# Short output projections computed feature-major, and squares added by VectorE ahead of one sum product

## The diff under test

Five output projections (the MLA's, the stick-breaking mixer's and the NSA's with 8 weight tiles, and two cross attentions' with 4) are computed by a new `split_feature_rows`: the weight is stationary, hT's layout is written directly, two chunks of 256 tokens in each of banks 4 to 7, and in the last tile each bank is finished before the next is begun. VectorE adds each finished bank to hT; the copies to `tok` and the transposes are not made there. The long output projections (MLP, retention, PEER) stay as they were. Ahead of six sums of squares (x, the latents of the MLA, mem, hT ahead of both cross attentions and of the stick-breaking mixer), VectorE adds the chunks of squares together, and TensorE makes one product with the ones (two for the latents). The other sums, those of the MLP norms and the last one of the block, keep their eight products. `value_rows` now waits, bank by bank, for the residual that reads the bank.

```diff
--- before.py
+++ after.py
@@ -407,6 +407,7 @@
         final_normed = sem("final_normed")
         final_shaped = sem("final_shaped")
         h_squared = sem("h_squared")
+        squares_folded = sem("squares_folded")
         silu_ready = sem("silu_ready")
         ret_scored = sem("ret_scored")
         ret_decayed = sem("ret_decayed")
@@ -433,6 +434,7 @@
         dve_lifted = sem("dve_lifted")
         sums_turned = sem("sums_turned")
         bank_summed = sem("bank_summed")
+        pair_summed = sem("pair_summed")
         high_ready = sem("high_ready")
         low_ready = sem("low_ready")
         row_high = sem("row_high")
@@ -812,7 +814,7 @@
             units, operands, loads = Count(), Count(), [0] * RING
             panels = Count()
             items, outs, hidden = Count(), Count(), Count()
-            split, lifts, earlies, cuts = Count(), Count(), Count(), Count()
+            split, lifts, earlies, cuts, folds = Count(), Count(), Count(), Count(), Count()
 
             def slot_ready(dmas=1):
 
@@ -940,7 +942,14 @@
                         mm = nc.tensor.matmul(ps[:, to, 0:T], ones, sq[:, c, :], start=c == 0, stop=c == C - 1)
                 mm.then_inc(stats_done, 1)
 
-            def value_rows(first_bank, chunk_ready=None, beside=None, x_parts=(x_high, x_low)):
+            def folded_sums(chunks, to=7):
+
+                pe.wait_ge(squares_folded, folds.up())
+                for a, c in enumerate(chunks):
+                    mm = nc.tensor.matmul(ps[:, to, a * T:(a + 1) * T], ones, sq[:, c, :], start=True, stop=True)
+                mm.then_inc(stats_done, 1)
+
+            def value_rows(first_bank, chunk_ready=None, beside=None, x_parts=(x_high, x_low), bank_freed=None):
 
                 xh, xl = x_parts
 
@@ -953,6 +962,8 @@
                             pe.wait_ge(low_ready, split.n + k + 1)
                         for b in range(TB):
                             for half in range(2):
+                                if bank_freed and k == 0 and i == 0:
+                                    pe.wait_ge(*bank_freed(2 * b + half))
                                 mm = nc.tensor.matmul(ps[:, first_bank + 2 * b + half, :], x[:, k, b * P:(b + 1) * P],
                                                       w[:, k % 2, half * 512:(half + 1) * 512], start=k == 0 and i == 0,
                                                       stop=True, skip_group_check=True)
@@ -1028,6 +1039,48 @@
                 turn(CLOSING_ORDER[2])
                 turn(CLOSING_ORDER[3]).then_inc(sums_turned, 1)
 
+            def split_feature_rows(count, freed, order=range(4)):
+
+                n0, r0 = split.n, cuts.n
+
+                def high_part(f, xh, xl, w, start=False):
+                    dst = ps[:, 4 + f // 2, (f % 2) * T:(f % 2 + 1) * T]
+                    nc.tensor.matmul(dst, w[:, f * P:(f + 1) * P], xh, start=start, stop=True, skip_group_check=True)
+                    return nc.tensor.matmul(dst, w[:, f * P:(f + 1) * P], xl, start=False, stop=True, skip_group_check=True)
+
+                def low_part(f, xh, w):
+                    dst = ps[:, 4 + f // 2, (f % 2) * T:(f % 2 + 1) * T]
+                    return nc.tensor.matmul(dst, w[:, f * P:(f + 1) * P], xh, start=False, stop=True, skip_group_check=True)
+
+                for k in range(count):
+                    pe.wait_ge(high_ready, n0 + k + 1)
+                    pe.wait_ge(x_cut, r0 + k + 1)
+                    xh, xl = x_high[:, k % RING, :], x_low[:, k % RING, :]
+                    wh, wl = w_high[:, k % 2, :], w_low[:, k % 2, :]
+                    if k < count - 1:
+                        for f in range(C):
+                            if k == 0 and f % 2 == 0 and 4 + f // 2 in freed:
+                                pe.wait_ge(*freed[4 + f // 2])
+                            high_part(f, xh, xl, wh, start=k == 0 and f % 2 == 0)
+                        pe.wait_ge(low_ready, n0 + k + 1)
+                        for f in range(C):
+                            mm = low_part(f, xh, wl)
+                        mm.then_inc(panel_used, 1)
+                        continue
+                    for b in order:
+                        high_part(2 * b, xh, xl, wh)
+                        high_part(2 * b + 1, xh, xl, wh)
+                        if b == order[0]:
+                            pe.wait_ge(low_ready, n0 + k + 1)
+                        low_part(2 * b, xh, wl)
+                        mm = low_part(2 * b + 1, xh, wl)
+                        if b == order[-1]:
+                            mm.then_inc(panel_used, 1)
+                        else:
+                            mm.then_inc(pair_summed, 1)
+                split.up(count)
+                cuts.up(count)
+
             def masked(dst):
 
                 return nc.tensor.matmul(dst, ident_r[:, :], causal_r, start=False, stop=True, skip_group_check=True)
@@ -1111,16 +1164,6 @@
                 return body
 
 
-            def sums_of(event, src, parts):
-
-                for a, chunks in enumerate(parts):
-                    for c in chunks:
-                        if (c - chunks[0]) % 2 == 0:
-                            pe.wait_ge(event, 1 if len(parts) > 1 else (c - chunks[0]) // 2 + 1)
-                        mm = nc.tensor.matmul(ps[:, 7, a * T:(a + 1) * T], ones, src[:, c, :],
-                                              start=c == chunks[0], stop=c == chunks[-1])
-                mm.then_inc(stats_done, 1)
-
             pe.wait_ge(const_loaded, 16)
             wait_operand()
             for i in range(3):
@@ -1135,7 +1178,7 @@
                                               xn[:, c, :], start=c == 0, stop=c == C - 1)
                 mm.then_inc(unit_done, 1)
                 if i == 0:
-                    sums_of(x_squared, sq, [range(C)])
+                    folded_sums([0])
             wait_operand()
             for i in range(4):
                 s = slot_ready(4)
@@ -1152,8 +1195,8 @@
                                           start=c == 0, stop=c == QC - 1)
                 mm.then_inc(unit_done, 1)
                 if i == 0:
-                    sums_of(lat_squared, sq, [range(QC), range(QC, QC + KVC)])
-            sums_of(mem_squared, sq, [range(C, 2 * C)])
+                    folded_sums([0, QC])
+            folded_sums([C])
             pe.wait_ge(first_loaded, 16)
             all_taken()
             u = open_unit()
@@ -1205,20 +1248,20 @@
                 return mm
             pe.wait_ge(mask_ready, 2)
             attend_pairs(MLA_H // 2, 1, 1, mla_scores, mla_weigh)
-            split_token_rows(C, freed={7: (out_taken, outs.n)})
+            split_feature_rows(C, {7: (out_taken, outs.n)})
 
             def cross_and_mlp(l):
 
                 def beside(k):
-                    if k == 3:
-                        late_squares(2)
+                    if k == 5:
+                        folded_sums([0], 2)
                     if l == 0 and k == 5:
                         wait_operand()
                         for b in range(TB):
                             mm = nc.tensor.transpose(ps[:, 3, b * P:(b + 1) * P], mem_rstd[:, b * P:(b + 1) * P], ident)
                         mm.then_inc(factor_turned, 1)
                 pe.wait_ge(mem_split, (l + 1) * C)
-                value_rows(4, None, beside, (m_high, m_low))
+                value_rows(4, None, beside, (m_high, m_low), lambda b: (h_ready, EVENT[f"cross{l}"] * (C // 2) + b + 1))
                 pe.wait_ge(x_split, (EVENT[f"cross{l}"] + 1) * C)
                 assert units.n == UNITS[f"cross{l}"] and units.n % BANKS == 0
                 for q in range(2):
@@ -1251,8 +1294,8 @@
                                               start=kb == 0, stop=kb == 1)
                     return mm
                 attend(XA_H, 1, scores, turn_full, weigh)
-                split_token_rows(4, freed={7: (out_taken, outs.n)})
-                split_columns(FF // 2, late_squares)
+                split_feature_rows(4, {7: (out_taken, outs.n)})
+                split_columns(FF // 2, lambda: late_squares(4))
                 hidden.up(FF // 2)
                 split_token_rows(FF, lambda bank: (hidden_ready, hidden.n - FF // 2 + 1))
 
@@ -1260,8 +1303,8 @@
 
 
             def factor(k):
-                if k == 3:
-                    late_squares(0)
+                if k == 5:
+                    folded_sums([0], 0)
                 if k == 6:
                     wait_operand()
                     for b in range(TB):
@@ -1315,7 +1358,7 @@
                         mm = nc.tensor.matmul(ps[:, 6 + p, e * T + P:(e + 1) * T], VT[:, 1, cols],
                                               sb_keep[:, 4 + g, k * P:(k + 1) * P], start=False, stop=True, skip_group_check=True)
                     mm.then_inc(sb_out, 1)
-            split_token_rows(C, freed={6: (sb_lifted, 3), 7: (sb_lifted, 4)})
+            split_feature_rows(C, {6: (sb_lifted, 3), 7: (sb_lifted, 4)})
```

(110 more changed lines are left out.)

## The computation

```python
def rmsnorm(x, g):
    xf = x.astype(jnp.float32)
    y = xf * lax.rsqrt(jnp.mean(xf * xf, axis=-1, keepdims=True) + EPS)
    return (y * g.astype(jnp.float32)).astype(x.dtype)

def mla_mixer(h, cos, sin, w_dkv, g_q, g_kv, w_uq, w_ukv, w_o):
    lat = h @ w_dkv
    c_q = rmsnorm(lat[..., :MLA_Q_LORA], g_q)
    c_kv = rmsnorm(lat[..., MLA_Q_LORA:MLA_Q_LORA + MLA_KV_LORA], g_kv)
...
    return o.reshape(B, S, MLA_HEADS * MLA_V) @ w_o        # 1024 x 1024

def mem_cross_attn(h, m, w_q, w_kv, w_o):
...
    return o.reshape(B, S, MEM_HEADS * MEM_HEAD_DIM) @ w_o # 512 x 1024

def first_block(...):
    h = x
    for i in range(DEPTH):                                 # DEPTH = 2
        a = rmsnorm(h, norm_mix[i])
        h = h + (mla_mixer if i == 0 else stick_breaking_mixer)(a, ...)
        h = h + mem_cross_attn(rmsnorm(h, norm_cross[i]), rmsnorm(mem, norm_mem[i]), ...)
        h = h + sq_relu_mlp(rmsnorm(h, norm_mlp[i]), mlp_w_in[i], mlp_w_out[i])
    return rmsnorm(h, norm_final)
...
def nsa(...):
...
    return o @ w_o                                         # 1024 x 1024, then a layer norm of the sum
```

## Where the time went without the edit

| | us |
|---|---|
| time, median of 3 runs | 2866.96 (2866.87 to 2867.48) |
| profiled execution, its own time | 2867.59 |
| span of the profile | 2865.9 |
| TensorE busy | 2771.6 (97%) |
| VectorE busy | 1991.8 (69%) |
| ScalarE busy | 1439.5 (50%) |
| granted TensorE clock, mean | 0.989 |

### Profiler output for the unedited kernel

How to read it: one execution, slowest core, us unless ns; L and a number is a source line. 1 busy time by engine, 2 the same in 40 slices (tenths; PEclk the granted TensorE clock), 3 DMA queues, 4 the chain that set the end, 5 groups by cost and what they waited for, 6 DMA issues and landing times.

```text
span 2865.9 us, 51296 instructions
## 1 busy us (share of the span) xinstructions
PE 2771.6 (97%) x17444; PEld 2482.7 (87%) x17444; DVE 1991.8 (69%) x3738; ACT 1439.5 (50%) x2391; POOL 497.9 (17%) x390
## 2 busy tenths in 40 slices
PE   8999999999999899999999999999899999999998
PEld 6779888798799799999988888776899999988886
DVE  4567975689855759966866666527679858766666
ACT  2444554544554544557855455206445558655454
POOL 1000100011100000677700000000003777300000
PEclk9999999999999999999999999999999999999999
DMA  8649974499764455676556666540445765566663
GB/s 280 233 116 268 368 252 132 126 277 363 298 190 133 132 170 180 185 181 151 139 196 216 214 213 214 127 137 30 141 161 183 180 173 139 163 214 211 218 213 131
DMA packets 355208, 547.88 MB, mean 191 GB/s; under 512 B 71074, under 2 KB 251682, under 8 KB 354467
## 3 DMA queue, kind: packets, MB, share of 16 engines
q1 hardware_dynamic: 303618, 471.46, 51.7%
q0 software_dynamic: 51488, 75.11, 10.0%
HBM read 545.33 MB, written 15.84 MB: 196 GB/s over the span
## 4 chain that ended last, share of the span: by engine, by line
PE 92%; DVE 4%; DMA 2%; ACT 1%; issue 1%; SPq 0%; DVEq 0%; ACTq 0%
PE ps L1013 34%; PE ps L909 13%; PE ps L905 13%; PE ps L906 13%; PE ps L956 4%; PE ps L1369 2%; DMA tile_ring<-mlp_w_in 1%; PE ps L1480 1%; PE ps L983 1%; PE ps L1134 1%; PE ps L865 1%; PE ps L876 1%; PE ps L940 1%; PE ps L1507 1%; PE ps L1558 1%
## 5 line engine op out<-in xcount | busy, mean ns | idle before, releaser
L905 PE MATMUL ps<-x_high,w_high 128*128 128x256 f32 x3264 | 818.2, 288 | 20.4 <-DVE x_low L2871 11.0
L906 PE MATMUL ps<-x_low,w_high 128*128 128x256 f32 x3264 | 806.8, 284 | 0.0
L905 PEld LDWEIGHTS ps<-x_high,w_high 128*128 128x128 f32 x3264 | 630.5, 193 | 27.7 <-issue 13.8
L802 POOL DMA_INDIRECT by_key<-spare x256 | 428.8, 1675 | 1272.5 <-DVE spare L2946 1155.7
L906 PEld LDWEIGHTS ps<-x_low,w_high 128*128 128x128 f32 x3264 | 631.4, 193 | 0.3
L2343 DVE TENSOR_TENSOR w_low<-tile_ring,w_high 128x1024 fp32r<-128x1024 f32 x254 | 311.4, 1226 | 246.7 <-ACT w_high L1830 246.7
L909 PE MATMUL ps<-x_high,w_low 128*128 128x256 f32 x3264 | 461.3, 284 | 1.4 <-DVE w_low L3155 1.4
L1830 ACT ACTIVATE w_high<-tile_ring 128x1024 fp32r<-128x1024 f32 x254 | 269.5, 1061 | 341.1 <-PE ps L1013 341.1
L2034 ACT ACTIVATE w_high<-tile_ring 128x1024 fp32r<-128x1024 f32 x256 | 270.7, 1058 | 315.0 <-PE ps L909 303.5
L909 PEld LDWEIGHTS ps<-x_high,w_low 128*128 128x128 f32 x3264 | 424.2, 193 | 1.6 <-DVE w_low L3155 1.6
L2932 DVE TENSOR_TENSOR w_low<-tile_ring,w_high 128x1024 fp32r<-128x1024 f32 x256 | 312.9, 1223 | 105.2 <-ACT w_high L2034 104.9
(11 more groups left out here) (381 smaller groups left out, 3215.6 us busy)
## 6 DMA issues: line engine op xcount, KB each, us to landing
tile_ring<-peer_u SPq DMA_DIRECT2D x256, 512.0 KB
tile_ring<-peer_v SPq DMA_DIRECT2D x256, 512.0 KB
arena<-mod_w POOLq DMA_DIRECT2D x112, 512.0 KB, 6.6
tile_ring<-mlp_w_in SPq DMA_DIRECT2D x64, 512.0 KB
tile_ring<-mlp_w_out SPq DMA_DIRECT2D x64, 512.0 KB
tile_ring<-ret_w_in SPq DMA_DIRECT2D x48, 512.0 KB
tile_ring<-peer_w_q SPq DMA_DIRECT2D x32, 512.0 KB
by_key<-zero_rows POOLq DMA_DIRECT2D x16, 896.0 KB, 5.8
```

The source lines that it names most:

```text
L802: pool.indirect_dma_start(out=flat, out_offset=bass.IndirectOffsetOnAxis(ap=slot_at[0:SCATTER, n:n + 1], axis=0), in_=slot_weight[0:SCATTE ...
L905: nc.tensor.matmul(dst, cols, x_high[:, c, :], start=c == 0, stop=False)
L906: nc.tensor.matmul(dst, cols, x_low[:, c, :], start=False, stop=False)
```

## Expected

TensorE was taken to bound nearly every place touched. Sums 13.5 us plus seams less tiles 6 us made 19.5 us, of which weight loads may take back 1 us: 2848.5 us, 8 in 10 between 2842 and 2856.

## Timing with the edit

New time over old: 0.9940, so faster.

| | before | after |
|---|---|---|
| median, us | 2867.20 (4 runs, 2866.87 to 2867.48) | 2849.05 (4 runs, 2847.72 to 2854.40) |
| ratio after to before | | 0.9940, 95% interval 0.9923 to 0.9957 |
| profiled execution, its own time | 2867.59 | 2854.40 |
| span of the profile | 2865.9 | 2852.7 |
| TensorE busy | 2771.6 (97%) | 2755.5 (97%) |

The kernel is 18.2 us faster (0.6%).

A forecast was written before the change was run, and what follows sets the result against it.

The forecast's parts named there:

- the projections 5 us, weight loads taken off: Five output projections: seams save 10 us, tiles cost 4, leaving 6; second MLP's weight loads may take back 1 us.
- TensorE bounds the kernel at the sums, and seven of eight products go: Six sums of squares: five lose seven products, 3.0 us each, the latents' three, 1.3 us; 16.3 us gross, 13.5 stay.
- A feature-major tile costs 2.88 us against 2.73 us: Output projections: weight-stationary tiles take 2.88 us, token-major ones 2.73 us, adding about 4 us over 32 tiles.
- From the projection to the values product the seam gains 0.5 us: Closing tile to values product, 4.73 us before: tile 2.88 us, last residual holds values about 1.5; 0.5 saved, two seams 1.
- From the cross attention to the MLP the seam gains 3.4 us, twice: Closing tile to MLP's second column product, 13.2 us before: residuals start earlier, saving 3.4 us, at two seams 6.8 us.
- Weight loads of the second MLP take back 1 us: Second MLP: its weight loads, on the chain, may take back 1 us of the 19.5 us gain.
- At the NSA's layer norm 2.3 us of seam less 1.2 us of tiles: NSA's layer norm: 5 us from closing tile to sums; banks now end under it, and 2.3 us go.
- the earlier start of the first residual: Cross attention to MLP: VectorE's chain of residuals starts 0.9 us behind the tile's start, not 4.2; 3.4 us saved.
- The way to be slower: VectorE's added work delays low parts and stationary weights changed every 256 columns cost 3.4 us a tile: 2873 us; slower 0.02.

## Afterwards

### Why the prediction was right, and which of its terms were off

The forecast was 2848.5 us, between 2842 and 2856, and faster; the kernel takes 2849.05 us. The main cause of the 18.2 us is that products which stood on TensorE's own chain were removed: with the six short sums alone, and every projection as before, the kernel took 2856.33 us against 2866.66, 10.3 us less. The rest came with the feature-major projections: 7.3 us as the difference between the sums alone and the whole change (2856.33 and 2849.05 us), 4.9 us when they were made alone (2861.80 us). So the two single changes, 10.3 and 4.9 us, fall 3.0 us short of 18.2 us; the runs of the kernel with the projections alone spread over 8 us, so this gap is not resolved.

That the total came within 0.6 us is luck in part. The forecast gave the sums 13.5 us, and they brought 10.3 us; it gave the projections 5 us, weight loads taken off, and they brought 7.3 us beside the sums. Two errors of opposite sign cancelled.

- **TensorE bounds the kernel at the sums, and seven of eight products go (forecast 16.3 us gross, 13.5 us net): right in kind, 3 us too much.** At the two cross norms the kernel with nothing but the short sums gained 2.8 us each, close to the 3.0 us of seven products. In the kernel after, the x sum gave 3.0 us and the latents' 1.3 us. The term failed in two places. At the mixer's norm, VectorE's reciprocal of 1.75 us, waiting for the root, stood ahead of a low part that TensorE needed, and TensorE waited 1.6 us for it; with the short sums alone the gain there was 1.0 us, and with this low part made ahead of the reciprocal in the kernel after it was 2.9 us. At the memory's sum only 0.8 us stayed of 3.0: the product waited 1.25 us for VectorE's additions, and VectorE's rope work behind them came 0.4 us later still.

- **A feature-major tile costs 2.88 us against 2.73 us: right.** The chain after has 102.81 and 105.69 us for the low parts of two tiles in a row, 2.88 us. Over 32 tiles that is 4.8 us, where the forecast put about 4.

- **From the projection to the values product the seam gains 0.5 us, and longer tiles take more than that: right in kind, slightly too low.** By these terms the MLA's and the mixer's projections would each lose some 0.5 us (0.5 us of seam less 1.0 us for eight tiles). The MLA's values product began 2.88 us behind the closing tile's start and no longer 4.73, but then waited for banks 6 and 7. With the projections alone, the MLA's stretch was 0.95 us shorter and the values stretch behind it 0.90 us longer; at the mixer it was 0.69 us against 0.88 us.

- **From the cross attention to the MLP the seam gains 3.4 us, twice: 3.1 us in the first layer, 4.1 us in the second.** From the closing tile to the MLP's second column product the first seam shrank from 13.2 to 10.1 us, since VectorE's first residual starts 1.0 us behind the closing tile's start and no longer 4.0 us. With the tiles' 0.6 us off, 2.4 us were left in the stretch up to the next mixer. The second seam shrank from 13.2 to 9.1 us, and to 9.8 us with the projections alone; part of this is clock, as 3.4 us of it were lost at and behind the seam before, none after and 1.7 us with the projections alone.

- **Weight loads of the second MLP take back 1 us: open; between 0.4 and 2.0 us were lost there.** From the end of this MLP's sum of squares to its long output projection it took 93.5 us before, 93.9 us after and 95.5 us with the projections alone, while in the first MLP this was 87.3 us in all three. Waits for weight loads stand on the chain in the second MLP, in four places with 42.6 us together before and 42.5 us after. That these loads make the difference is likely and not shown. Over the whole stretch from the second cross projection to the end of the second MLP the kernel after gained 3.3 us, the kernel with the projections alone 1.1 us.

- **At the NSA's layer norm 2.3 us of seam less 1.2 us of tiles: held, but the clock hid it in the kernel after.** From the closing tile to the layer norm's first sum 2.9 us pass instead of 4.9 us. With the projections alone, the stretch from the first PEER's layer norm to the NSA's was 1.6 us shorter at equal lost clock. In the kernel after it was 0.2 us longer than before, with 1.7 us more of clock lost in it.

- **What makes the projections pay is the bank order of the last tile.** With feature-major projections and all low parts at the end of the last tile, the kernel took 2859.34 us, 10.3 us more than with the bank order and 3.0 us more than with token-major projections and the same sums. The forecast did put the seam's gain on the earlier start of the first residual (0.9 us behind the tile's start), and that is the step that the run bears out; it did not foresee that TensorE's clock is a part of it: the seven runs of that kernel had a mean granted clock of 0.987 or 0.988, the four runs of the kernel after 0.989 or 0.990.

- **The way to be slower, that changing stationary weights every 256 columns costs 3.4 us a tile, did not come.** Consecutive products start 0.12 us apart, 2.88 us a tile. The 2873 us that the forecast named for this case is not worked out in it.

The f32 product of the sums costs 3.45 / 8 = 0.43 us for 256 columns, an fp32r product of the same size 0.12 us, so a sum of eight cost as much as 29 of the large products. The Trainium skill, "FP8 and Floating Point Precision", § TensorE Precision Notes, says that true FP32 takes four passes through the array. If an fp32r product takes one, that makes a ratio of four; the ratio in this trace is 3.6, so the trace is near the rule.

### What to carry to other kernels

Where TensorE is the chain, small f32 reductions on it are dear (here 0.43 us a product against 0.12 us in fp32r): add the chunks on an engine with room and leave TensorE one product, but put nothing that waits for the result (here the reciprocal) ahead of work that TensorE needs next. The layout that saves copies and transposes paid here only when the last tile released its banks one after the other, so that the next engine started under it; the tile itself cost more. Runs of one kernel spread over up to 8 us here, so read a gain of less than that stretch by stretch in the traces, with the granted clock beside it, before believing the total.

### What the runs showed of the hardware

TensorE's clock goes with a good part of the scatter. Of 17 runs of the kernel before, the ten with a mean granted clock of 0.990 took 2865.12 to 2867.17 us, the five with 0.989 took 2867.32 to 2868.55 us, and the two with 0.988 took 2871.91 and 2872.25 us.

The busy time by stretch, kernel before and kernel after, around the same layer norm behind the retention (granted clock behind the five engines):

```profile
990.00:996.00 6.00, 3.72 (x16) 2.96 (x16) 2.83 (x4) 5.26 (x8) 0.00 (x0) 1.00 0.00 0
```

```profile
974.00:980.50 6.50, 5.41 (x16) 4.14 (x16) 1.68 (x3) 4.09 (x7) 0.00 (x0) 0.74 0.00 0
```

The sum of the squares, 16 pieces, took 3.72 us at the full level (2.4 GHz) and 5.41 us where part of it ran at the half level (1.2 GHz); nothing in this code was changed, and the wait ahead of it was 1.98 us in both. Such a loss was 1.7 us here, and 3.3 us at the second seam below. It fell on different stretches in different kernels: on the mixer's values in the kernel after (1.67 us); on the same values, and on those of both cross attentions behind the longer bank wait, in the kernel whose last tiles left all low parts to the end; and on none of these in the kernel before. Over the whole profile, (1 - granted clock) x span is 30.6 us before, 32.3 us after, 36.3 us with all low parts at the end of the last tile, and 28.8 us with the mixer's low part made ahead of the reciprocal. As an estimate from these, the two profiled executions, before and after, differ by up to 1.7 us less than they would at equal clock: 13.2 us of span and not 14.9. The runs without a trace have their mean clock on record to three digits. Two of the four runs after had 0.990, as the fastest ten before did; they took 2847.72 and 2848.29 us, against a median of 2866.2 us of those ten. So at the same rounded clock the difference is 18.2 us, and the profiled execution after (0.989, 2854.40 us) is a slow one of its kernel. It is 6.4 us slower than those two; a mean clock of 0.990, rounded as it is, stands for 27 to 30 us lost, so by estimate 2 to 5 us of the 6.4 us are clock.

A part of the scatter stands in no granted clock. The first 16 products of the program, in 32 pieces, are the same in every kernel and took different times; the chain before and after:

```profile
10.56 9.81 PE ps L1134 x32
```

```profile
10.46 10.10 PE ps L1177 x32
```

Their pieces start 0.43 us apart at first and 0.22 us apart later. The long distance came 12 times before and 13 times after, 8 times with the short sums alone and 6 times with all low parts at the end of the last tile. The profile has a granted clock of 1.00 there. One distance is twice the other, as with the half and the full level, but that it is the clock is not shown.

The Trainium skill, "TensorE: Matmul & The Clock Gate", § Part 1: The HAM clock gate, says that the clock is halved or restored by how busy TensorE has been; the slow stretches here do lie at and behind waits of TensorE, so the traces agree. The seam from cross attention to MLP in the second layer shows the other side, a mean clock of 0.67 before and 1.00 after:

```profile
569.00:579.00 10.00, 7.57 (x37) 6.62 (x36) 8.48 (x15) 6.66 (x13) 0.00 (x0) 0.67 0.19 52
```

```profile
555.00:565.00 10.00, 8.18 (x58) 7.16 (x58) 7.84 (x15) 7.62 (x14) 0.00 (x0) 1.00 0.38 109
```

There the earlier residuals shortened TensorE's waits (the MLP's first product waited 0.84 us for the low part of its input, where it had waited 2.16 us), and the products behind kept the full clock in this execution.
